# Sliding-window attention masked by GpSimd's affine select on the exponentials in place of mask matmuls

**Profile.** One profiled execution on the slowest core, in us unless ns is written; L12 is line 12 of the kernel. 1 busy time (PEld: TensorE's weight loads), 2 busy tenths in 40 slices (PEclk: granted clock), 3 DMA queues, 4 the chain that ended last, 5 costly groups with the idle time before them and its releaser, 6 DMA issues.

```text
span 3205.6 us, 49224 instructions; the slowest of 8 cores (3073.6 to 3205.6 us)
## 1 busy us (share of the span) xinstructions
PE 2983.5 (93%) x15620; PEld 1381.9 (43%) x15620; DVE 1715.8 (54%) x3595; ACT 1354.7 (42%) x2174; POOL 381.3 (12%) x788
## 2 busy tenths in 40 slices
PE   2569989999999999999999999999999999999997
PEld 1234444444444444444444444444444444444443
DVE  2536746565555556565555656565644544545353
ACT  3355344435444444435444444435344343342331
POOL 0010210102020100102020101102020020100101
PEclk9769999999999999999999999999988888888887
DMA  8969754544444443444444443544443343433333
GB/s 247 306 202 308 254 181 135 165 153 146 145 149 150 146 147 130 165 154 145 146 148 151 146 151 128 171 146 152 152 135 126 109 143 122 130 122 112 99 125 125
DMA packets 219340, 502.23 MB, mean 157 GB/s; under 512 B 16144, under 2 KB 125712, under 8 KB 215120
## 3 DMA queue, kind: packets, MB, share of 16 engines
q1 hardware_dynamic: 195120, 412.30, 40.8%
q0 software_dynamic: 23968, 86.78, 7.3%
HBM read 443.45 MB, written 55.57 MB: 156 GB/s over the span
## 4 chain that ended last, share of the span: by engine, by line
PE 82%; DMA 7%; issue 4%; ACT 3%; DVE 2%; POOL 1%; SPq 1%; ACTq 0%; DVEq 0%; POOLq 0%
PE ps L616 19%; PE ps L627 18%; PE ps L647 17%; PE ps L523 14%; PE ps L598 7%; DMA sb_wsu<-ws_bf 2%; PE ps L561 2%; PE ps L500 2%; PE ps L556 1%; DMA sb_fT<-ada_w 1%; ACT sb_px L742 1%; DMA ws_bf<-sb_wsi 1%; PE ps L574 1%; DMA sb_fT<-w_o 1%; PE ps L533 1%
## 5 line engine op out<-in xcount | busy, mean ns | idle before, releaser
L616 PE MATMUL ps<-sb_hTf,sb_wsu 128*128 128x512 bf16 x2816 | 701.7, 396 | 34.8 <-DMA sb_wsu<-ws_bf 20.1
L647 PE MATMUL ps<-sb_wdn,sb_fT 128*128 128x512 bf16 x2816 | 709.8, 396 | 0.0
L627 PE MATMUL ps<-sb_hTf,sb_wsu 128*128 128x512 bf16 x2816 | 696.5, 393 | 0.0
L523 PE MATMUL ps<-sb_hTm,sb_wsi 128*128 128x512 bf16 x2176 | 521.3, 391 | 8.2 <-DVE sb_yTc L897 4.1
L982 DVE SCALAR_TENSOR_TENSOR sb_a1b<-ps,sb_fcw,sb_a1b 128x511 f32<-128x511 f32 x352 | 263.3, 748 | 494.4 <-ACT sb_a1b L763 494.2
L616 PEld LDWEIGHTS ps<-sb_hTf,sb_wsu 128*128 128x128 bf16 x2816 | 278.2, 101 | 380.9 <-issue 156.1
L627 PEld LDWEIGHTS ps<-sb_hTf,sb_wsu 128*128 128x128 bf16 x2816 | 283.4, 101 | 358.1 <-issue 109.5
L647 PEld LDWEIGHTS ps<-sb_wdn,sb_fT 128*128 128x128 bf16 x2816 | 278.2, 101 | 328.4 <-issue 118.4
L763 ACT ACTIVATE sb_a1b<-ps,sb_fcb,sb_fcw 128x512 f32<-128x512 f32 x352 | 271.4, 771 | 276.6 <-PE ps L616 272.4
L662 ACT ACTIVATE sb_junk<-sb_xin 128x1024 bf16<-128x1024 f32 x192 | 202.4, 1054 | 370.5 <-DVE sb_xin L966 324.5
L523 PEld LDWEIGHTS ps<-sb_hTm,sb_wsi 128*128 128x128 bf16 x2176 | 217.3, 100 | 281.8 <-issue 75.5
(11 more groups left out here) (118 smaller groups left out, 2572.3 us busy)
## 6 DMA issues: line engine op xcount, KB each, us to landing
sb_wsu<-ws_bf SPq DMA_DIRECT2D x330, 512.0 KB, 3.5
sb_wdn<-wdn_bf SPq DMA_DIRECT2D x150, 512.0 KB, 3.8
sb_wsi<-ws_bf SPq DMA_DIRECT2D x135, 512.0 KB, 4.5
out<-sb_xin POOLq DMA_DIRECT2D x64, 512.0 KB, 3.8
sb_xin<-x POOLq DMA_DIRECT2D x52, 512.0 KB, 5.2
sb_xin<-w_up_l SPq DMA_DIRECT2D x22, 1024.0 KB, 8.9
sb_xin<-ada_w SPq DMA_DIRECT2D x12, 1024.0 KB, 12.5
sb_fT<-ada_w SPq DMA_DIRECT2D x12, 1024.0 KB, 15.2
```

What stands on the lines that cost most here:

```text
L523: ins = e.matmul(ps[bank][:, :], lhsT=wsi[piece % NWI][:, kc, a % 2 * 128:(a % 2 + 1) * 128], rhs=hTm[:, kc, :], start=kc == 0, stop=kc == 7)
L616: ins = e.matmul(ps[t % 2][:, :], lhsT=wsu[n % NWU][:, kc, 0:128], rhs=hTf[:, kc, :], start=kc == 0, stop=kc == 7)
L627: ins = e.matmul(ps[2 + j % 2][:, :], lhsT=wsu[n % NWU][:, kc, 128:256], rhs=hTf[:, kc, :], start=kc == 0, stop=kc == 7)
L647: ins = e.matmul(ps[tt][:, :], lhsT=fT[:, j, tt * 128:(tt + 1) * 128], rhs=wdn[w % NWD][:, j - DB[b][0], :], start=j == 0, stop=j == NJ - 1)
```

**Old kernel.**

- measured time: 3094.41 us
- the profiled execution, span of the slowest core (core 5): 3205.6 us
- spans in it of cores 0 to 3, mean granted clock: 3073.6 to 3080.8 us, 0.981 to 0.982
- spans in it of cores 4 to 7, mean granted clock: 3193.0 to 3205.6 us, 0.929 to 0.934
- TensorE (PE), busy share of core 5: 93%
- VectorE (DVE): 54%
- ScalarE (ACT): 42%
- GpSimd (POOL): 12%

**Task.**

```python
# mixer: h = adaLN(RMSNorm(x)); proj = h @ w_in + b_in; split to q, k, v, gb, gc, xs; rope on q and k
keys = concat(previous block, own block)               # blocks of 128 tokens, window 128
scores = einsum('bnqhgd,bnkhd->bnhgqk', qb, keys) / sqrt(64)     # 8 q heads, 2 kv heads
diff = qi + BLOCK - kj
band = (diff >= 0) & (diff < WINDOW)
valid = band & ((blk > 0) | (kj >= BLOCK))
scores = where(valid, scores, -1e30)
probs = softmax(concat(scores, sink))[..., :-1]
y_attn = einsum('bnhgqk,bnkhd->bnqhgd', probs, vals)
y_conv = gc * causal_dwconv3(gb * xs)
x = x + g1 * (concat(rms_norm(y_attn), rms_norm(y_conv)) @ w_o)
# channel sub-layer: h = adaLN(RMSNorm(x)); u = h @ w_up
x = x + g2 * ((silu(causal_dwconv3(gate)) * val) @ w_down)
out = rms_norm(x)
```

**Patch.** The mask matmuls (identity times a mask of -30000, added to the scores in PSUM) go, with the mask tiles and their load. In their place GpSimd runs an affine select in place on each tile of exponentials, one round after the scores, and writes zero where the mask forbids. The value product waits for GpSimd in place of ScalarE and comes at stage 3 in place of 2; all later stages move by one, so that a chunk has 16 attention rounds. The first of them has a cost of 3.0 in place of 1.5, and the span in which attention rounds are placed changes from (0.66, 0.94) to (0.665, 0.955).

```diff
--- before.py
+++ after.py
@@ -56,8 +56,8 @@
         yield ("t1", t), 1.8
     for t in range(23):
         yield ("win", t), 2.2
-    for t in range(15):
-        yield ("att", t), 1.5
+    for t in range(16):
+        yield ("att", t), 3.0 if t == 0 else 1.5
     for t in range(11):
         yield ("wo", t), 2.2
         if t in (3, 5):
@@ -110,7 +110,7 @@
 
 FFN_COST = sum(cost for _, cost in ffn_rounds(1))
 EARLY_TAB = [("tab", 0), ("tab", 1)]
-SPANS = [(("tab", "n1", "t1", "win"), 0.02, 0.63), (("att", "wo", "t2"), 0.66, 0.94)]
+SPANS = [(("tab", "n1", "t1", "win"), 0.02, 0.63), (("att", "wo", "t2"), 0.665, 0.955)]
 
 
 def round_order(nch):
@@ -396,8 +395,8 @@
                 sq_at["n2", c, t // 2 - 1] = len(sq_at) + 1
             elif kind == "fin" and t < 4:
                 sq_at["fn", c, t] = len(sq_at) + 1
-            elif kind == "att" and t >= 5 and t % 2 == 1 and t <= 11:
-                sq_at["at", c, (t - 5) // 2] = len(sq_at) + 1
+            elif kind == "att" and t >= 6 and t % 2 == 0 and t <= 12:
+                sq_at["at", c, (t - 6) // 2] = len(sq_at) + 1
 
         def ring_loads(n, first, ring):
 
@@ -556,12 +555,9 @@
                                 e.matmul(ps[places[kg][0]][:, :],
                                          lhsT=kr[ksl][64 * kg:64 * kg + 64, kcol * 128:(kcol + 1) * 128],
                                          rhs=qr[64 * kg:64 * kg + 64, :, qb * 128:(qb + 1) * 128], start=True,
-                                         stop=False)
-                            for kg in range(2):
-                                e.matmul(ps[places[kg][0]][:, :], lhsT=ident_b[:], rhs=maskb[1 - kb][:],
-                                         start=False, stop=True).then_inc(pe_sc, 1)
-                        elif stage == 2:
-                            q.wait_ge(ac_exp, exps(c, 2 * qb + 2))
+                                         stop=True).then_inc(pe_sc, 1)
+                        elif stage == 3:
+                            q.wait_ge(gp_mk, exps(c, 2 * qb + 2))
                             if u < 2:
                                 q.wait_ge(dv_rcv, c + 1)
                             else:
@@ -574,7 +570,7 @@
                                     ins = e.matmul(po[:, i, :], lhsT=pT[qb % 2 * 4 + 2 * kb + g][:, i * 128:(i + 1) * 128],
                                                    rhs=Vaug[vsl][:, vt, g, :], start=kb == kk[0], stop=kb == 1)
                             ins.then_inc(pe_pv, 1)
-                        elif stage == 7 and g == 1:
+                        elif stage == 8 and g == 1:
                             bank, before = att_bank(c, ("yt", qb))
                             q.wait_ge(dv_yn, 4 * c + qb + 1)
                             q.wait_ge(*before)
@@ -741,10 +737,10 @@
                                 bank, _ = att_bank(c, ("sc", 2 * u + kg))
                                 e.activation(out=pT[qb % 2 * 4 + 2 * (u % 2) + kg], in_=ps[bank][:, :], func=AF.Exp,
                                              scale=0.125).then_inc(ac_exp, 1)
-                        elif stage == 4 and g == 1:
+                        elif stage == 5 and g == 1:
                             q.wait_ge(dv_ya, 8 * c + u + 1)
                             square("at", c, qb, yat[qb % 2][:], 512)
-                        elif stage == 7 and g == 1:
+                        elif stage == 8 and g == 1:
                             bank, _ = att_bank(c, ("yt", qb))
                             q.wait_ge(pe_yt, 4 * c + qb + 1)
                             e.activation(out=yTa[:, :, qb * 128:(qb + 1) * 128],
@@ -779,10 +775,6 @@
             q.wait_ge(d_small, 16 * SMALL)
             e.tensor_copy(out=ident_b[:], in_=cst_f[:, 0:128])
             e.tensor_copy(out=rperm_b[:], in_=cst_f[:, 128:256])
-            for i_ in range(2):
-                e.tensor_scalar(out=maskb[i_][:].rearrange("p (h q) -> p h q", h=4),
-                                in0=cst_f[:, 256 + i_ * 128:256 + (i_ + 1) * 128].unsqueeze(1).broadcast_to([128, 4, 128]),
-                                scalar1=-1.0, scalar2=30000.0, op0=ALU.add, op1=ALU.mult)
             e.memset(ones_b[:], 1.0)
             e.memset(halfpi[:], math.pi / 2)
             e.memset(ucar[:].rearrange("p a b -> p (a b)"), 0.0)
@@ -931,9 +923,9 @@
                         q.wait_ge(pe_ss, c + 1)
                         e.tensor_scalar(out=ss["rc"][:, sK * 4:sK * 4 + 4], in0=ps[7][:, 0:4], scalar1=1.0 / 512,
                                         scalar2=EPS, op0=ALU.mult, op1=ALU.add).then_inc(dv_rcv, 1)
-                    for stage, u in skewed(8, 8)[t]:
+                    for stage, u in skewed(8, 9)[t]:
                         qb, g = divmod(u, 2)
-                        if stage == 3:
+                        if stage == 4:
                             n = 8 * c + u
                             hs = slice(g * 4, (g + 1) * 4)
                             q.wait_ge(pe_pv, n + 1)
@@ -950,7 +942,7 @@
                                             in0=po[:, :, 0:64],
                                             in1=rec[:, hs].unsqueeze(2).broadcast_to([128, 4, 64]),
                                             op=ALU.mult).then_inc(dv_ya, 1)
-                        elif stage == 6 and g == 1:
+                        elif stage == 7 and g == 1:
                             i = sK * 4 + qb
                             q.wait_ge(gp_r["at"], 4 * c + qb + 1)
                             q.wait_ge(pe_yt, 4 * c + qb - 1)
@@ -1094,8 +1087,17 @@
                         steps += 1
                         e.tensor_tensor(out=ry["rc"][:, sK * 4:sK * 4 + 4], in0=ss["rc"][:, sK * 4:sK * 4 + 4],
                                         in1=nhalf[:], op=ALU.pow).then_inc(gp_r["rc"], 1)
-                    if t >= 5 and t % 2 == 1 and t <= 11:
-                        root("at", c, (t - 5) // 2, 1.0 / 512)
+                    for stage, u in skewed(8, 9)[t]:
+                        if stage == 1 and (c, u) != (0, 0):
+                            cur = u % 2 == 1
+                            for kg in range(2):
+                                q.wait_ge(ac_exp, exps(c, u) + kg + 1)
+                                p = pT[u // 2 % 2 * 4 + 2 * (u % 2) + kg].rearrange("p (h q) -> p h q", h=4)
+                                e.affine_select(out=p, in_=p, pattern=[[0, 4], [1 if cur else -1, 128]],
+                                                compare_op=ALU.is_ge, fill=zero, base=0 if cur else -1,
+                                                channel_multiplier=-1 if cur else 1).then_inc(gp_mk, 1)
+                    if t >= 6 and t % 2 == 0 and t <= 12:
+                        root("at", c, (t - 6) // 2, 1.0 / 512)
                 elif kind == "fin":
                     if t < 4:
                         root("fn", c, t, 1.0 / D)
```

More of the change, by code:

```diff
@@ L184, in build_nc @@
     rperm_d = din("rperm", [128, 128])
-    masks_d = din("masks", [128, 256])
     invf_d = din("invf", [128, 1])
@@ L216, in build_nc @@
         Vaug = [sb(f"Vaug{s}", [128, 4, 2, 65], BF16) for s in range(2)]
-        maskb = [sb(f"maskb{i}", [128, T], BF16) for i in range(2)]
         px = sb("px", [128, 8, T], BF16)
@@ L348, in build_nc @@
         gp_st = sem("gp_st")
+        gp_mk = sem("gp_mk")
         cast_done = {name: sem("cast_" + name) for name in ("ac", "dv")}
@@ L353, in build_nc @@
         ORDER = round_order(NCH)
-        SMALL = 16
+        SMALL = 15
         OB = [7, 4]
@@ L426, in att_uses @@
             uses = []
-            for t in range(15):
-                for stage, u in skewed(8, 8)[t]:
-                    if stage == 7 and u % 2 == 1:
+            for t in range(16):
+                for stage, u in skewed(8, 9)[t]:
+                    if stage == 8 and u % 2 == 1:
                         uses.append(("yt", u // 2))
@@ L1062, in gpsimd_program @@
             e.memset(phalf[:], 0.5).then_inc(gp_set, 1)
+            zero = e.to_reg(0.0)
             q.wait_ge(gp_set, 1)
@@ L1144, in sync_program @@
             small = [(cst_f[:, 0:128], ident_d[:, :]), (cst_f[:, 128:256], rperm_d[:, :]),
-                     (cst_f[:, 256:512], masks_d[:, :]), (invf[:], invf_d[:, :]),
+                     (invf[:], invf_d[:, :]),
                      (adabc[:], adabc_d[:, :]), (n1g[:], n1g_d[:, :]), (n2g[:], n2g_d[:, :]),
@@ L1261, in _host_consts @@
             rperm[m - 32, m] = 1.0
[L1262 to L1266, removed]
     inv = (np.float32(10000.0) ** (-(np.arange(32, dtype=np.float32)) / np.float32(32))).astype(np.float32)
     invf = np.tile(inv, 4)[:, None].astype(np.float32)
-    return ident, rperm, masks, invf
+    return ident, rperm, invf
 def _col(v):
@@ L1311, in _prep_shared @@
     fcb = _col(np.asarray(ffn_conv_b[0], f))
-    ident, rperm, masks, invf = _host_consts()
+    ident, rperm, invf = _host_consts()
     return {
@@ L1332, in _prep_shared @@
         "rperm": rperm,
-        "masks": masks,
         "invf": invf,
```

**Forecast.** The prediction took TensorE to bound the kernel and summed 3094 - 51 (masks) - 10 (wider first round) + 23 (GpSimd) = 3056 us, with 8 in 10 between 3028 and 3125 us.

**Effect.** Run time went up by 3.1%.

The kernel takes 3193.95 us (median; before 3094.64 us on the same chip), a ratio of 1.0312 with a 95% interval of 1.0291 to 1.0332: 3.1% slower. That is outside the predicted range of 3028 to 3125 us, and on the other side of it from the forecast.

A forecast was written before the change was run, and what follows sets the result against it.

The forecast's parts named there:

- TensorE bounds the kernel: Whole kernel: TensorE is 93% busy, so time removed from it leaves the total unless a new wait takes its place.
- the estimate of 54 us: TensorE's removed mask matmuls: a pair holds the engine for about 0.43 us, and 127 units give 54 us.
- the 51 predicted: Gain from removing the mask matmuls: 54 us, less 3 us that chunk 0 keeps as it waits for weights and casts.
- The wider first round: Start of a chunk's attention: one more down round fills TensorE's 1.64 us wait for exponentials; 15 x 0.7 us, 10 us gained.
- GpSimd adds 1.5 us a chunk: GpSimd's queue: sixteen selects per chunk at 0.9 us, with powers and roots, finish late at the end; 23 us added.
- The way to slower: GpSimd sets the units' pace if a select takes 1.2 us or more: 2.4 us net in 15 chunks, 3130 us; slower 0.29.
- Its second figure: The same slower case with GpSimd at 1.5 us a select: about 3225 us.

**Why the prediction was wrong.**

**The main cause.** The 3.1% come from the order of GpSimd's instructions, not from the selects' duration. A norm's root is two or three small steps on GpSimd that turn a sum of squares into a factor. The first selects of a chunk stood behind the root of the final norm's first tile, which waits for a square that ScalarE makes behind a table load and the first exponentials, and behind two powers of 1 us each. In a middle chunk the first exponential was done at about 1668.55 us, but GpSimd waited for the square until 1670.30, ran the root and the powers, and began the selects at 1673.13; TensorE waited 3.17 us for the first value product and 2.95 us again for a later one. With the powers and the final norm's roots put behind selects, and nothing else changed, the kernel went from 1.0312 to 1.0001 of the time before. Moving one root a chunk alone brought 1.0105 (1.0055 to 1.0154), moving the powers alone 1.0178 (1.0116 to 1.0240). The two intervals overlap, but both are ratios to the same runs of the kernel before; side by side, moving the root gave 3115.5 to 3125.1 us and moving the powers 3143.4 to 3144.7 us, so the root was the larger part. The traces say the same of the first stall: without the root ahead of them the powers ran while ScalarE loaded its table and made the first exponentials, and the stall was gone; with the powers moved and the root left, 1.20 us of it stayed.

**TensorE bounds the kernel, and what leaves it leaves the time unless a new wait comes.** The new wait came. Masks and selects both left out, in the changed rounds, TensorE's busy time was 2793.0 us in place of 2848.0, 55 us less, near the estimate of 54 us from the spacing of the matmuls. But in the kernel before, leaving out the masks alone lowered it by 44.2 us only and gave a ratio of 0.9897, 32 us and not the 51 predicted: TensorE's waits for the exponentials grew from 37.0 to 48.6 us, for weights from 22.5 to 27.9 us, and the down matmuls took 678.8 us in place of 671.0. The mask matmuls had filled time in which TensorE otherwise waits for ScalarE, and behind the longer first wait (1.74 us in place of 1.64 in a middle chunk) the granted clock read 0.62 in place of 1.00.

**The wider first round, put at a gain of 10 us.** The changed rounds as a whole cost 14 us: 0.9941 against 0.9897, both without masks and selects. The wait that the step looked at did shrink by what it said, from 1.64 us to 0.88 in a middle chunk, but the next round then waited 0.65 us for its exponentials: in all, the wait for them ahead of the scores was only 6 us smaller. The value product, a round later, no longer waited 13.2 us for them, while TensorE's wait for the normalised tile ahead of the transposes grew from 9.2 to 57.2 us. The step priced one round and not the later ones that moved with it; whether the added round, the later stages or the new span made the 48 us was not separated.

**GpSimd adds 1.5 us a chunk, late at the end, at 0.9 us a select.** This is the step that turned the sign: the term was 23 us, and the selects cost 115 us (1.0312 against 0.9941 with everything but the selects the same). The select was guessed too long (it took 0.68 us on average), and its cost too small, because the sum added durations in the queue and left out waits in it. It had GpSimd done with the last select 18.6 us after the first exponential: 14.4 for selects, 2.1 for powers, 2.1 for roots. In the middle chunk it took 23.2 us, though the sixteen selects took 9.9 and the powers 2.0: four roots and the issue of a store took 5.5, and for 6.0 GpSimd stood idle. Of these, 4.9 lay ahead of two roots that waited for ScalarE's squares, and for about 3.5 of them exponentials were ready for a select. The stall was foreseen only at the end of a chunk; there were two, one at the very start. TensorE's waits for selects came to 123.2 us, of which the longest, 15.7 us, lies in chunk 0 in place of a 14.1 us wait for VectorE; some 7 us a chunk are left for the other fifteen.

**The way to slower was priced for another reason.** It needed a select of 1.2 us or more. The slower result came with one of 0.68 us. Its second figure, about 3225 us at 1.5 us a select, also doesn't follow from its first: 4.8 us more in each of 15 chunks on 3130 us gives some 3200.

**The clock was not in the sum at all.** Against the same kernel without selects, it has 75.5 us more idle time on TensorE and, for the same matmuls, 45.6 us more busy time. After the 3.17 us stall the granted clock read 0.50 of full, 1.2 GHz, for a window of 4 us in which TensorE was never idle; without the stall, in the reordered kernel, it read 1.00 through the whole stretch. The Trainium skill, TensorE: Matmul & The Clock Gate, Part 1, says that the clock is throttled or released by how busy TensorE has been recently; the trace agrees, with 0.83 us busy in the 4 us window ahead of the half clock.

**Work of the selects as such.** With the selects done on a scratch tile that nobody waits for, the ratio was 1.0076 against 0.9941 without them: 1.3%, or some 42 us, is paid although TensorE waits for no select. The trace of one core shows 16.5 us of it in the wait for the normalised tile (57.2 to 73.7 us), whose roots are in the same queue, 8.5 us in the value product's wait for VectorE to divide an earlier unit's product (6.5 to 15.0), and 10 us in slower down matmuls (679.0 to 689.0). In that run the selects kept their place and their wait for the exponentials, so it does not part their work from their order. The wait for the selects adds 2.4%. These two parts aren't fixed costs: the reordered kernel, selects and waits included, was faster than the one with the selects on scratch. So of the 97 us lost, masks out gives about -32, changed rounds +14, selects beside the rest +42 and the wait for them +73, the last two including the clock. How much of the reordered kernel's remaining distance to 0.9941 is order and how much is load stays open.

**What to carry to other kernels.**

When a critical step moves to an engine that did only side work, list what stands ahead of it in that engine's queue and what each of those instructions waits for; an instruction of 0.2 us that waits for another engine holds back everything behind it. Put the critical instruction ahead of the side work, and read the new time by the order, before adding slack rounds or judging the operation too slow. Matmul time saved where TensorE is dense comes back only as far as the next engine (here ScalarE's exponentials) is ahead, and a stall of some microseconds can be charged again as slower matmuls.

**What the runs showed of the hardware.**

- An affine select of 128x512 bfloat16 in place took 636 ns at the median in the changed kernel (627 to 2430 ns).
- A select took longer beside one kind of VectorE operation. In the reordered kernel two selects that take 1.22 us elsewhere took 2.25 us, while VectorE ran an operation with two tiles of SBUF as inputs:

```profile
1633.70 2.25 POOL L1090 TENSOR_SCALAR_AFFINE_SELECT sb_px<-sb_px 128x512 bf16<-128x512 bf16 x2
...
1634.17 1.28 DVE L1015 SCALAR_TENSOR_TENSOR sb_xin<-sb_xin,sb_ry_fn,sb_gfin_b 128x1024 f32<-128x1024 f32 x1
...
1636.20 0.40 PE L570 MATMUL ps<-sb_Vaug,sb_px 128*128 128x65 bf16 x8 [1.80 <-POOL sb_px L1090]
```

  The pair lost 1.03 us, and TensorE waited 1.80 us behind it. In the changed kernel the first step of a root took 1.04 us in place of 0.19 beside the same VectorE operation. That the two engines share an interface is the likeliest reading; it was not isolated by a run. The Trainium skill, GPSIMD Engine Reference, Key points, says that GpSimd shares its SBUF interfaces with VectorE and contends with instructions that have two SBUF inputs; the trace agrees, with 2.25 against 1.22 us.
- The clock did not fall after every short stall: it stayed at 1.00 after that wait of 1.80 us, and read 0.57 in the window behind an equal one of 1.80 us in the kernel with one root moved, and 0.62 behind one of 1.74 us in the kernel before without masks.
